# Value transposes at the end of the attention slot, their copies one slot later, and another order of splits in the output projection of a two-layer decoder

**Trace summary.** One profiled execution on the slowest core, in us unless ns is written; L12 is line 12 of the kernel. 1 busy time (PEld: TensorE's weight loads), 2 busy tenths in 40 slices (PEclk: granted clock), 3 DMA queues, 4 the chain that ended last, 5 costly groups with the idle time before them and its releaser, 6 DMA issues.

```text
span 1259.2 us, 16994 instructions
## 1 busy us (share of the span) xinstructions
PE 1215.7 (97%) x5975; PEld 1000.7 (79%) x5975; DVE 805.7 (64%) x1251; ACT 554.7 (44%) x918; POOL 102.2 (8%) x133
## 2 busy tenths in 40 slices
PE   4899999999999999999999999899999999999998
PEld 3877888888788888878887877778788888878886
DVE  4966666666777777752256776767777777774226
ACT  4645666645444444431144553534544444442222
POOL 0300433333000000000011000001200000000000
PEclk9999999999999999999999999999999999999999
DMA  7421211112333333322241222122233333333552
GB/s 220 135 67 51 60 58 42 60 50 85 100 88 96 100 98 88 97 100 101 96 138 34 67 68 67 51 67 68 84 101 100 100 90 93 100 107 97 133 141 73
DMA packets 175702, 112.51 MB, mean 89 GB/s; under 512 B 20063, under 2 KB 167839, under 8 KB 175647
## 3 DMA queue, kind: packets, MB, share of 16 engines
q1 hardware_dynamic: 175646, 111.79, 29.9%
HBM read 107.58 MB, written 2.10 MB: 87 GB/s over the span
## 4 chain that ended last, share of the span: by engine, by line
PE 84%; DVE 9%; ACT 3%; issue 2%; POOL 1%; DMA 1%; DVEq 0%; SPq 0%; ACTq 0%; POOLq 0%
PE bank L1370 17%; PE bank L1371 16%; PE bank L1372 16%; PE bank L1657 8%; PE bank L1684 8%; DVE w_lo L896 2%; PE bank L1670 2%; PE bank L1697 2%; PE bank L1605 1%; PE bank L1529 1%; PE bank L1531 1%; PE bank L1530 1%; PE bank L1553 1%; PE bank L1554 1%; PE bank L1555 1%
## 5 line engine op out<-in xcount | busy, mean ns | idle before, releaser
L1370 PE MATMUL bank<-y_hi,w_hi 128*128 128x512 f32 x928 | 364.9, 393 | 4.0 <-DVE w_lo L896 2.5
L1372 PE MATMUL bank<-y_hi,w_lo 128*128 128x512 f32 x928 | 361.6, 390 | 0.0
L1371 PE MATMUL bank<-y_lo,w_hi 128*128 128x512 f32 x928 | 361.4, 389 | 0.0
L896 DVE TENSOR_TENSOR w_lo<-raw,w_hi 128x1024 fp32r<-128x1024 f32 x188 | 230.4, 1226 | 160.2 <-ACT w_hi L587 157.7
L587 ACT ACTIVATE w_hi<-raw 128x1024 fp32r<-128x1024 f32 x186 | 196.4, 1056 | 288.7 <-PE bank L1372 137.2
L1370 PEld LDWEIGHTS bank<-y_hi,w_hi 128*128 128x128 f32 x928 | 174.2, 188 | 42.9 <-issue 6.3
L1372 PEld LDWEIGHTS bank<-y_hi,w_lo 128*128 128x128 f32 x928 | 174.2, 188 | 36.9
L1371 PEld LDWEIGHTS bank<-y_lo,w_hi 128*128 128x128 f32 x928 | 174.3, 188 | 35.7 <-issue 1.0
L1657 PE MATMUL bank<-ar,w_hi 128*128 (+1 forms) x288 | 88.7, 390 | 0.8 <-DVE af L1131 0.8
L756 ACT ACTIVATE af<-af,conv 128x512 f32<-128x512 f32 x88 | 63.0, 716 | 35.8 <-DVE af L1131 35.8
L1684 PE MATMUL bank<-w_hi,ar 128*128 128x512 f32 x288 | 77.1, 389 | 0.8 <-DVE af L1131 0.8
(11 more groups left out here) (200 smaller groups left out, 1623.7 us busy)
## 6 DMA issues: line engine op xcount, KB each, us to landing
raw<-in_a_ffn_up SPq DMA_DIRECT2D x44, 512.0 KB, 3.8
raw<-in_b_ffn_up SPq DMA_DIRECT2D x44, 512.0 KB, 3.8
raw<-in_a_ffn_down SPq DMA_DIRECT2D x22, 512.0 KB, 3.2
raw<-in_b_ffn_down SPq DMA_DIRECT2D x22, 512.0 KB, 3.6
raw<-in_a_w_in SPq DMA_DIRECT2D x20, 512.0 KB, 3.8
raw<-in_w_kv_shared SPq DMA_DIRECT2D x12, 512.0 KB, 3.8
raw<-in_a_w_out SPq DMA_DIRECT2D x8, 512.0 KB, 3.5
raw<-in_b_w_in SPq DMA_DIRECT2D x8, 512.0 KB, 3.8
```

What stands on the lines that cost most here:

```text
L896: nc.vector.tensor_tensor(w_lo[:, m % SPLIT, :], raw[:, m % RAW, :], w_hi[:, m % SPLIT, :].bitcast(F32), ALU.subtract).then_inc(lo_done, 1)
L1370: mm(bank, w[0], y[0][:, k, :], start=(k == 0), stop=False)
L1371: mm(bank, w[0], y[1][:, k, :], start=False, stop=False)
L1372: last = mm(bank, w[1], y[0][:, k, :], start=False, stop=(k == KT - 1))
```

**Starting point.**

| | us |
|---|---|
| time, median of 3 (lowest to highest) | 1260.26 (1258.80 to 1260.99) |
| profiled execution, its own time | 1260.99 |
| profiled execution, span | 1259.2 |
| PE busy | 1215.7 (97%) |
| PE weight loads busy | 1000.7 (79%) |
| VectorE busy | 805.7 (64%) |
| ScalarE busy | 554.7 (44%) |
| GpSimd busy | 102.2 (8%) |

**Reference program.**

```python
def stick_breaking_attention(q, k, v):          # 12 heads of 64
    ...
        z = jnp.einsum('bqhd,bkhd->bhqk', q[:, q0:k_end], k[:, :k_end]).astype(jnp.float32) * scale
        ...
        log_stay = jnp.where(causal, -jax.nn.softplus(z), 0.0)
        later = lax.cumsum(log_stay, axis=3, reverse=True) - log_stay
        w = jnp.where(causal, jnp.exp(jax.nn.log_sigmoid(z) + later), 0.0)
        outs.append(jnp.einsum('bhqk,bkhd->bqhd', w.astype(v.dtype), v[:, :k_end]))

def self_decoder_layer(x, mem, norm_attn, w_in, w_out, ...):
    proj = rmsnorm(x, norm_attn) @ w_in
    q_sb, k_sb, v_sb, q_mem = jnp.split(proj, [SB_WIDTH, 2 * SB_WIDTH, 3 * SB_WIDTH], axis=-1)
    o_sb = stick_breaking_attention(_heads(q_sb, N_SB_HEADS), _heads(k_sb, N_SB_HEADS), _heads(v_sb, N_SB_HEADS))
    o_mem = memory_branch(q_mem, mem, norm_mem, w_mem_kv)
    x = x + jnp.concatenate([o_sb.reshape(b, s_len, SB_WIDTH), o_mem], axis=-1) @ w_out
    return x + conv_ffn(rmsnorm(x, norm_ffn), ffn_up, ffn_conv, ffn_down)
```

**Patch.** In every attention slot TensorE transposes a finished v tile last, behind values, scores and running sums, where it did so right behind the filling steps. ScalarE and VectorE make the two copies of that tile in the next slot, ahead of that slot's filling events, where they made them in the same slot behind them. In the output projections of both layers VectorE splits the next weight tile ahead of the low half of the FFN input, and makes that low half for the block just added, where it was one block behind.

```diff
 # ScalarE, slot t
+                for j in v_due(ATT_FILL, t - 1) if t else ():
+                    pair_v_high(j)
                 fill_events(ATT_FILL[t])
-                for j in v_due(ATT_FILL, t):
-                    pair_v_high(j)
                 for q, k in OUT_SLOT.get(t, ()):
                     out_event_a(q, k)
 # VectorE, out_event_a (the second layer's out_event alike, with absorb_low(3, ...))
                 if x % 2:
                     nc.vector.engine_nop().then_inc(evicted, 1)
-                if u and x:
-                    absorb_low(1, x - 1)
-                if x % 2:
                     ring(n + 2)
-                if u and x == KT - 1:
+                if u:
                     absorb_low(1, x)
 # VectorE, slot t
+                for j in v_due(ATT_FILL, t - 1) if t else ():
+                    pair_v_low(j)
                 fill_events(ATT_FILL[t])
-                for j in v_due(ATT_FILL, t):
-                    pair_v_low(j)
 # TensorE, slot t
                 fill(ATT_FILL[t])
-                for j in v_due(ATT_FILL, t):
-                    v_transpose(4 + j, TT)
                 for n, k in OUT_SLOT.get(t, ()):
                     out_step_a(n, k)
                 if 5 <= t < U + 5:
                     values(t - 5)
                 if t < U and t % 2 == 0:
                     z_scores(t)
                 if 3 <= t < U + 3:
                     later_sums(t - 3)
+                for j in v_due(ATT_FILL, t):
+                    v_transpose(4 + j, TT)
```

More of the change, by code:

```diff
@@ L1312, in out_event @@
                     nc.vector.engine_nop().then_inc(evicted, 1)
-                if u and x:
-                    absorb_low(3, x - 1)
-                if x % 2:
                     ring(n + 2)
-                if u and x == KT - 1:
+                if u:
                     absorb_low(3, x)
```

**Estimate beforehand.** TensorE was taken to bound the kernel where the change acts; stalls of 1.9 + 0.8 + 0.8 + 0.1 less 0.3 us gave +3.3 us, near 1263.3, taken as 1263.2 us, range 1260.2 to 1265.2 us.

**Effect.** The edit cost 0.52% of the run time.

The changed kernel takes 1266.53 us (median of 6, 1264.83 to 1268.31) against 1260.05 us before (median of 6, 1258.80 to 1261.24). The ratio is 1.0052, with a 95% interval of 1.0039 to 1.0065, so it is slower by about 6.5 us.

What follows compares the result with a forecast made beforehand.

Steps and rivals of the forecast that it cites:

- Its sum of 3.3 us: Attention stalls behind four pairs less removed waits: 1.9 + 0.8 + 0.8 + 0.1 - 0.3 = +3.3 us.
- The main step: In attention, a projection tile waits for the v copy two tiles before, now one slot later; TensorE stalls there.
- The fifth pair's stall: At the tile behind the fifth pair, the copy ends near 225.8 us or 0.4 sooner; TensorE stalls about 1.9 us.
- The fourth's: At the tile behind the fourth pair, ScalarE brings the maximum 1.3 us forward; TensorE stalls about 0.8 us.
- The third pair's 0.1 us: In attention behind the third pair, a possible added stall of 0.1 us.
- The last pair's 0.8 us: At the output tile behind the last pair, the copy ends near 252.05 us; a stall of about 0.8 us.
- the gain of at most 0.3 us: In attention, TensorE and ScalarE wait for each other less, saving 0.3 us at most.
- The step that failed: In the output projections, reordered splits move VectorE and ScalarE work inside idle time; no term given.
- The rival named ahead: In attention, ScalarE's earlier chain lets late copies beat the next tile: about 1259.6 us; within 0.2% had 0.34.

**Why the prediction was right in its direction and wrong in its size.**

It said 1263.2 us, about 3 us slower; the kernel became slower by 6.5 us, and 1266.53 us lies above the range that was given. (Its sum of 3.3 us on the 1260.26 us then measured gives 1263.6 and not the 1263.3 us it wrote, which is small beside the miss.)

**The bank was read rightly.** The main step was that a projection tile may start only when the v tile two before it has been copied out of its bank, and that the copy, one slot later and behind that slot's softplus maximum, comes after TensorE gets there. The trace after shows TensorE idle for 1.78 us until the fifth pair's copy, 1.12 us until the fourth's, and restarting about 0.2 us after each copy. With the change to attention alone, and the output projections as before, the kernel took 1263.28 us beside 1259.50 (ratio 1.0035, 1.0023 to 1.0047), and with the late copies alone 1265.69 us beside 1259.62 (1.0048). This is the main cause of the outcome: 4.2 of the 7.0 us that TensorE falls behind by the traces.

**Its sizes were near, but short.** The attention sum was forecast at 3.3 us and was 4.2 us. The fifth pair's stall was put at 1.9 us and was 2.03. The fourth's was put at 0.8 us and was 1.37: the maximum ahead of the copy was to come 1.3 us sooner because ScalarE is freed, but it ended at 192.02 us instead of 193.50, in an execution in which TensorE itself was 0.85 us ahead, so only about 0.6 us sooner, and the restart of 0.2 us was not in the sum. The third pair's 0.1 us was 0.45, by a wait for ScalarE and not for the bank. The last pair's 0.8 us was 0.63, and the gain of at most 0.3 us was 0.18 at that pair's transposes, 0.56 won less 0.38 given back.

**The step that failed was giving the output projections no term.** The reordering was taken to move VectorE's and ScalarE's work inside their idle time. With the new order of splits alone, and attention as before, the kernel took 1262.57 us beside 1259.50 (ratio 1.0027, 1.0018 to 1.0036); in the trace of the whole change it costs 2.8 us. The attention sum as it came out, 4.2 us, would by itself have stayed inside the range. VectorE had about 1.1 us idle for each two blocks before. The new order takes more. The low half made right after the first of two blocks waits 0.85 us for ScalarE's high half. The weight split after the second begins while GpSimd still adds to the sum of squares and takes 1.52 us instead of 1.23, so that the low half behind it begins 0.15 us after GpSimd's next add and lasts 1.77 us instead of 0.75. Two blocks take VectorE 6.13 us where TensorE's matmuls take 5.44. The lateness grows from pair to pair of the eight blocks, and TensorE waits for it at the first FFN tile, 0.66 us for the residual and 0.77 us for the last low half, in the first layer, and 0.60 and 0.77 us in the second.

**The collision decides, not the wait for the high half.** With GpSimd's add cut to 64 of 512 columns, which leaves out part of the norm, and the same new order of splits alone, every low half took 0.75 us, two blocks took 5.44 us and the kernel 1259.27 us beside 1259.50 before (ratio 0.9999), although the waits of 0.85 us were still there. With the split ahead and the low half still one block behind, so without those waits but with 0.93 us of waiting for ScalarE's weight copy, the kernel took 1264.60 us (ratio 1.0041), with the same 1.77 us low halves. The Trainium skill, SBUF — State Buffer, in the section Who interferes with whom, states that a VectorE instruction with two SBUF inputs contends with a GpSimd instruction that reads SBUF; the trace agrees, as this low half has two such inputs and ended 0.54 us after GpSimd's add (302.14 to 302.68 us). The order in which the low half belongs to the block just added and the split comes behind it was not run, so what that half of the reordering costs alone stays open.

**The rival named ahead did not happen.** It was that ScalarE, freed of waiting for transposes, brings the late copies in before TensorE needs the bank. The freed time is real: before, ScalarE waited 4.9 us in all for the transposes in attention, and after the change not at all. But it brought the maximum ahead of the fourth pair's copy only about 0.6 us forward, and TensorE still waited there.

**What to carry to other kernels.**

Where TensorE is full, a copy off its path still has a due time: the start of the next tile in the bank that it frees. Read the slack between the end of that copy and that start, and compare it with how far the copy moves. An idle share on an in-order engine is no licence to reorder it: add up one period in the new order, with the waits for other engines and with the durations that its instructions show beside GpSimd, and compare the sum with TensorE's period. Look at which of two colliding instructions begins first: here a shift of 0.3 us turned a low half of 0.75 us into one of 1.77.

**What the runs showed of the hardware.**

The low half (128x512, two inputs in SBUF) took 0.75 us alone. Beside GpSimd's add over 128x512 the traces show which of the two pays, and it is the one that begins second. Where the low half began 0.16 us ahead it took 0.75 us and the add 1.74; where it began 0.15 us behind it took 1.77 us and the add 1.38, and it ended 0.54 us after the add. A low half that began late under an add ended no sooner after it: before the change, one ran from 303.76 to 304.63 us, 0.55 us past the add's end at 304.08. Beside the add over 128x64 the low half always began first and took 0.75 us, and the add up to 0.89 us where it took 0.37 when the low half was nearly done.

The weight split, also with two inputs in SBUF, took 1.52 us where it began under an add, and 1.22 us where only its end met one: before the change, from 301.71 to 302.93 us with an add that began at 302.64.
